# The first Fourier input, its matrices and a mask kept in memory that both layers' programs share

**Profiler page.** How to read it: one execution, slowest core, us unless ns; L and a number is a source line. 1 busy time by engine, 2 the same in 40 slices (tenths; PEclk the granted TensorE clock), 3 DMA queues, 4 the chain that set the end, 5 groups by cost and what they waited for, 6 DMA issues and landing times. The chain is left out here.

```text
span 3606.5 us, 59523 instructions; the slowest of 8 cores (3584.4 to 3606.5 us)
## 1 busy us (share of the span) xinstructions
PE 3461.8 (96%) x18184; PEld 1686.1 (47%) x18184; DVE 2222.9 (62%) x4104; ACT 1404.0 (39%) x2458; POOL 1012.6 (28%) x996
## 2 busy tenths in 40 slices
PE   6999999999999999999999878999999999999996
PEld 3444444444444444444444438744444444444443
DVE  2356456646655755655674646686675868677675
ACT  3233433323433433343342225645363534535352
POOL 1000244522202211211220020233635434363642
PEclk9999999999999999999999988999999999999998
DMA  9895667686766776878786549756657676665754
GB/s 214 157 247 194 233 229 231 230 280 230 236 239 214 242 251 234 260 228 252 235 245 218 189 169 291 252 205 199 240 181 245 207 239 224 205 236 181 246 200 151
DMA packets 231042, 807.90 MB, mean 224 GB/s; under 512 B 19536, under 2 KB 89808, under 8 KB 188240
## 3 DMA queue, kind: packets, MB, share of 16 engines
q1 hardware_dynamic: 169696, 625.98, 52.1%
q0 software_dynamic: 61040, 178.12, 17.1%
HBM read 680.12 MB, written 162.53 MB: 234 GB/s over the span
## 5 line engine op out<-in xcount | busy, mean ns | idle before, releaser
L450 PE MATMUL bk<-s_hT,s_ring 128*128 128x512 bf16 x5760 | 1260.0, 381 | 14.4 <-DMA s_ring<-wb_in 6.2
L450 PEld LDWEIGHTS bk<-s_hT,s_ring 128*128 128x128 bf16 x5760 | 563.0, 98 | 698.7 <-issue 29.6
L478 PE MATMUL bk<-s_ring,s_YG 128*128 128x512 bf16 x1792 | 389.1, 379 | 0.0
L1335 PE MATMUL bk<-s_hA,s_ringb 128*128 128x512 bf16 x1536 | 343.2, 379 | 0.0
L1481 ACT ACTIVATE s_SA<-bk 128x512 f32<-128x512 f32 x320 | 186.5, 597 | 390.5 <-PE bk L1359 182.8
L843 DVE TENSOR_TENSOR s_xr<-bk,s_xr 128x512 f32<-128x512 f32 x128 | 87.2, 690 | 349.2 <-PE bk L478 316.3
L478 PEld LDWEIGHTS bk<-s_ring,s_YG 128*128 128x128 bf16 x1792 | 174.5, 98 | 208.6
L582 ACT ACTIVATE s_YG<-bk 128x512 bf16<-128x512 f32 x256 | 152.8, 597 | 297.1 <-PE bk L450 297.1
L1335 PE MATMUL bk<-s_S,s_ringb 128*128 128x512 bf16 x1152 | 260.4, 379 | 0.9 <-DVE s_SA L1596 0.9
L1789 POOL TENSOR_SCALAR s_VN<-s_VR,s_rstd 128x256 bf16<-128x256 f32 x128 | 136.9, 1084 | 340.0 <-DVE s_rstd L46 340.0
L1335 PEld LDWEIGHTS bk<-s_hA,s_ringb 128*128 128x128 bf16 x1536 | 148.2, 98 | 178.2 <-issue 3.8
(11 more groups left out here) (187 smaller groups left out, 5130.2 us busy)
## 6 DMA issues: line engine op xcount, KB each, us to landing
s_ring<-wb_in SPq DMA_DIRECT2D x168, 1024.0 KB, 7.4
s_ringb<-WU SPq DMA_DIRECT2D x336, 512.0 KB, 4.7
s_ring<-wb_out SPq DMA_DIRECT2D x60, 1024.0 KB, 6.0
s_xr<-x SPq DMA_DIRECT2D x68, 512.0 KB, 8.5
s_ring<-wb_df SPq DMA_DIRECT2D x32, 1024.0 KB, 14.1
X<-s_xr POOLq DMA_DIRECT2D x64, 512.0 KB, 4.3
s_xn<-x SPq DMA_DIRECT2D x14, 2048.0 KB, 14.7
WU<-s_wp POOLq DMA_DIRECT2D x24, 896.0 KB, 5.7
```

The costliest lines, as they stand in the source:

```text
L450: ins = e.matmul(out=bank(*key)[:], lhsT=sv[:, k, ec * 128:(ec + 1) * 128], rhs=h[:, k, :], start=(k == 0), stop=(k == 7))
L478: ins = e.matmul(out=bank("out", j, m)[:], lhsT=Y[:, ek, r * 128:(r + 1) * 128], rhs=sv[:, ek % 4, hf * 512:(hf + 1) * 512], start=(ek == ...
L1335: ins = e.matmul(out=bank(kind, p, P, q)[:], lhsT=lhsT, rhs=rhs, start=(k == 0 and P in FIRST), stop=(k == 3), skip_group_check=P not in F ...
```

**Timings so far.**

| | us |
|---|---|
| time, 3 runs | 3625.78 median (3610.33, 3625.78, 4049.52) |
| profiled execution | 3608.3, span of its slowest core 3606.5 |
| spans of the 8 cores | 3584.4 to 3606.5 |
| busy on the slowest core | TensorE 3461.8 (96%), VectorE 2222.9, ScalarE 1404.0, GpSimd 1012.6 |

**Computes.**

```python
def even_layer(x, g, w_in, conv_w, pool_w, pool_scale, w_out):
    h = rmsnorm(x, g)
    p = jnp.einsum('bsd,de->bse', h, w_in)      # width 6144: convolution and pooling mixers with gates
...
    return x + jnp.einsum('bse,ed->bsd', y, w_out)

def odd_layer(x, g, w_in, sgu_norm_g, sgu_ws, sgu_bs, fnet_w, w_out):
    h = rmsnorm(x, g)
    p = jnp.einsum('bsd,de->bse', h, w_in)
    c_u, c_v, c_z, d_f, d_z = jnp.split(p, ODD_SPLITS, axis=-1)
    y_c = chunked_sgu(c_u, c_v, sgu_norm_g, sgu_ws, sgu_bs) * jax.nn.silu(c_z)
    y_d = fourier_mixer(d_f, fnet_w) * jax.nn.silu(d_z)
    y = jnp.concatenate([y_c, y_d], axis=-1)
    return x + jnp.einsum('bse,ed->bsd', y, w_out)

def fourier_mixer(f, w_grp):
    bsz, s, _ = f.shape
    f32 = f.astype(jnp.float32).reshape(bsz, s, 4, 256)
    spec = jnp.real(jnp.fft.fft2(f32, axes=(1, 3), norm='ortho'))
    y = jnp.einsum('bsgc,gcd->bsgd', spec, w_grp.astype(jnp.float32))
    return y.reshape(bsz, s, 1024)
```

**Change tried.**

`early`, 4 MB of on-chip memory, is set aside for both programs. In the first it holds `xn`, `hT` and `wp`, in the second F's first buffer (`Ft[0]`), and later `hA` and four of the seven ring buffers. `MAb`, `MC0` and the mask `msk` are also kept for both, and the first program loads them. At its end, the first program's SP queue loads 96 of the 128 partitions of F's first buffer when the scatters of all units but the last are done, and the other 32 when the last unit's (`f_last`) are. `MCt` is zeroed in four pieces with two semaphores, and each load into it waits for its own.

```diff
--- before.py
+++ after.py
@@ -49,6 +49,7 @@
 NRING = 5
 NRINGB = 7
 NUNIT = 42
+NTASK = 24
 KINDS = ("cv", "dz", "cz", "cu")
 KCOL = {"cu": 0, "cv": 1024, "cz": 2048, "dz": 4096}
 STORED = ("P1", "P2", "P6", "P5", "P7", "P4", "P3")
@@ -161,6 +162,17 @@
         def sbt(ph, name, shape, dt):
             return ph.enter_context(nc.sbuf_tensor("s_" + name, shape, dt))
 
+        early = sbt(st, "early", [128, NB, 256], BF16)
+        earlyv = early[:].rearrange("p b c -> p (b c)")
+        Fv = Fs.rearrange("(a b) c -> a b c", b=NB)
+        f_in = sems("fa_f_in", 2)
+        EARLY = 96
+        MAb = sbt(st, "MAb", [128, 128], BF16)
+        MC0 = sbt(st, "MC0", [128, 2, 128], BF16)
+        msk = sbt(st, "msk", [128, 6], F32)
+        msk_in = sem("fa_msk_in")
+        ma_in = sem("fa_ma_in")
+
         with ExitStack() as ph:
             ring = [sbt(ph, "ring%d" % i, [128, 4096], BF16) for i in range(NRING)]
             g0r = sbt(ph, "g0r", [128, D], F32)
@@ -174,13 +186,13 @@
             invt = sbt(ph, "invt", [128, 128], F32)
             beta = sbt(ph, "beta", [128, 1], F32)
             idx = sbt(ph, "idx", [128, NTILE], I32)
-            xn = sbt(ph, "xn", [128, 4, D], F32)
+            xn = earlyv[:, 0:8192].bitcast(F32).rearrange("p (r d) -> p r d", r=4)
             junk = sbt(ph, "junk", [128, D], BF16)
             ss = [sbt(ph, "ss%d" % i, [128, 4], F32) for i in range(2)]
             rs = [sbt(ph, "rs%d" % i, [128, 4], F32) for i in range(2)]
             rt_ = [sbt(ph, "rtmp%d" % i, [128, 4], F32) for i in range(2)]
             hb = [sbt(ph, "hb%d" % i, [128, D], BF16) for i in range(4)]
-            hT = sbt(ph, "hT", [128, 8, 512], BF16)
+            hT = earlyv[:, 8192:12288].rearrange("p (k t) -> p k t", k=8)
             Ue = [sbt(ph, "Ue%d" % i, [128, 8, 514], BF16) for i in range(2)]
             Ve = [sbt(ph, "Ve%d" % i, [128, 8, 528], BF16) for i in range(2)]
             YG = [sbt(ph, "YG%d" % i, [128, 16, 512], BF16) for i in range(2)]
@@ -191,7 +203,7 @@
             e8 = sbt(ph, "e8", [128, 8], F32)
             xr = [sbt(ph, "xr%d" % i, [128, D], F32) for i in range(4)]
             HF = sbt(ph, "HF", [128, 8192], BF16)
-            wp = sbt(ph, "wp", [128, 8, 512], BF16)
+            wp = earlyv[:, 12288:16384].rearrange("p (o c) -> p o c", o=8)
             wf = sbt(ph, "wf", [128, 2, 256], F32)
             wt = sbt(ph, "wt", [128, 2, 128], F32)
             h1T = HF[:, 0:4096].rearrange("p (k t) -> p k t", k=8)
@@ -228,6 +240,7 @@
             x1_out = sems("l0_x1_out", 4)
             ht_out = sem("l0_ht_out")
             f_out = sem("l0_f_out")
+            f_last = sem("l0_f_last")
             cast_out = sem("l0_cast_out")
             wp_in = sem("l0_wp_in")
             wf_in = sem("l0_wf_in")
@@ -335,6 +348,8 @@
                                      (g1r, g1_d.partition_broadcast(128))):
                         e.dma_start(out=dst[:], in_=src).then_inc(const_in, 16)
 
+                    e.dma_start(out=msk[:], in_=msk_d).then_inc(msk_in, 16)
+
                     def load_x(i):
                         e.wait_ge(h_done, 4 if i == 2 else 4 * i)
                         e.dma_start(out=xn[:], in_=x_d[i * 512:(i + 1) * 512, :].rearrange("(r p) d -> p r d", p=128)
@@ -404,6 +419,17 @@
                             w += 1
                         if i <= NU:
                             load_xr(i - 1)
+                    e.wait_ge(*full("ab", NU - 1, 7))
+                    e.wait_ge(h_done, 4 * NU)
+                    e.wait_ge(unit_out, 16 * NTASK)
+                    e.wait_ge(f_out, 16 * 4 * (NU - 1))
+                    for q in range(4):
+                        e.dma_start(out=early[0:EARLY, q * 16:(q + 1) * 16, :], in_=Fv[0:EARLY, q * 16:(q + 1) * 16, 0:256]
+                                    ).then_inc(f_in[0], 16)
+                    e.wait_ge(f_last, 16 * 4)
+                    for q in range(4):
+                        e.dma_start(out=early[EARLY:128, q * 16:(q + 1) * 16, :], in_=Fv[EARLY:128, q * 16:(q + 1) * 16, 0:256]
+                                    ).then_inc(f_in[0], 16)
 
                 @block.tensor
                 def _(e):
@@ -923,6 +949,8 @@
                     for w in range(7, NW0):
                         if is_cast(w):
                             cast_w(w)
+                    e.dma_start(out=MAb[:], in_=MA_d).then_inc(ma_in, 16)
+                    e.dma_start(out=MC0[:].rearrange("p q n -> p (q n)"), in_=MC0_d).then_inc(ma_in, 16)
                     ncast = 0
                     chp = Chain(chainp)
                     loads_done = [0, 0]
@@ -997,7 +1025,7 @@
                             e.wait_ge(*evd("df", j, r))
                             e.wait_ge(*evd("df", j, 4 + r))
                             e.indirect_dma_start(out=Fs, out_offset=bass.IndirectOffsetOnAxis(ap=idx[:, j * 4 + r:j * 4 + r + 1], axis=0),
-                                                 in_=FS[:, r, :], in_offset=None).then_inc(f_out, 16)
+                                                 in_=FS[:, r, :], in_offset=None).then_inc(f_last if j == NU - 1 else f_out, 16)
 
                     store_x1(0)
                     for i in range(2, NU + 2):
@@ -1027,14 +1055,12 @@
                     for r in range(4):
                         e.wait_ge(x1_out[r], 16 * NU)
                     e.wait_ge(ht_out, 16 * NU)
-                    e.wait_ge(f_out, 16 * 4 * NU)
+                    e.wait_ge(f_out, 16 * 4 * (NU - 1))
+                    e.wait_ge(f_last, 16 * 4)
                     e.wait_ge(cast_out, 16 * ncast)
                     e.wait_ge(unit_out, 16 * len(TASKS))
 
         with ExitStack() as ph:
-            MAb = sbt(ph, "MAb", [128, 128], BF16)
-            MC0 = sbt(ph, "MC0", [128, 2, 128], BF16)
-            msk = sbt(ph, "msk", [128, 6], F32)
             rot = sbt(ph, "rot", [128, 2, 63], F32)
             wsT = sbt(ph, "wsT", [128, 512], BF16)
             sgug = sbt(ph, "sgug", [128, 8], F32)
@@ -1046,13 +1072,14 @@
             rtmp = sbt(ph, "rtmp", [128, 2, 16], F32)
             Pt1 = sbt(ph, "Pt1", [128, 8, 512], BF16)
             with ExitStack() as ov:
-                Ft = [sbt(ov, "Ft%d" % i, [128, NB, 256], BF16) for i in range(2)]
+                Ft = [early, sbt(ov, "Ft1", [128, NB, 256], BF16)]
                 MCt = sbt(ov, "MCt", [128, 2, NJ, 2, 128], BF16)
                 TT = sbt(ov, "TT", [128, 128, 128], BF16)
                 PQ = sbt(ov, "PQ", [128, 2, NT], BF16)
 
-            hA = sbt(ph, "hA", [128, 2, 8, 512], BF16)
-            ring = [sbt(ph, "ringb%d" % i, [128, 4, 512], BF16) for i in range(NRINGB)]
+            hA = earlyv[:, 0:8192].rearrange("p (b k t) -> p b k t", b=2, k=8)
+            ring = [earlyv[:, 8192 + i * 2048:10240 + i * 2048].rearrange("p (k c) -> p k c", k=4) for i in range(4)]
+            ring += [sbt(ph, "ringb%d" % i, [128, 4, 512], BF16)[:] for i in range(4, NRINGB)]
             S1 = sbt(ph, "S1", [128, 4, 512], BF16)
             S2 = sbt(ph, "S2", [128, 4, 512], BF16)
             S4 = sbt(ph, "S4", [128, 4, 512], BF16)
@@ -1083,11 +1110,8 @@
             def xq(b, r):
                 return xq1[:, r, :] if b else xq0[:, r, :]
 
-            msk_in = sem("fa_msk_in")
-            ma_in = sem("fa_ma_in")
             mc_in = sems("fa_mc_in", 2)
-            f_in = sems("fa_f_in", 2)
-            mc_zero = sem("fa_mc_zero")
+            mc_zero = sems("fa_mc_zero", 2)
             pq_out = sem("fa_pq_out")
             rot_done = sem("fa_rot_done")
 
@@ -1103,8 +1127,6 @@
                 order.extend(fa_tiles(g))
                 order.extend(c_tiles(g))
             number(order)
-
-            Fv = Fs.rearrange("(a b) c -> a b c", b=NB)
 
             def on_act(*key):
                 return POS[key][0] % 2 == 1
@@ -1185,12 +1207,10 @@
                             e.dma_start(out=Ft[g % 2][:, q * 16:(q + 1) * 16, :],
                                         in_=Fv[:, q * 16:(q + 1) * 16, g * 256:(g + 1) * 256]).then_inc(f_in[g % 2], 16)
 
-                    load_f(0)
-                    e.dma_start(out=msk[:], in_=msk_d).then_inc(msk_in, 16)
                     mcv = MCt[:].rearrange("p a j q n -> p a (j q n)")
-                    e.wait_ge(mc_zero, 2)
                     for q in range(2):
                         for ab in range(2):
+                            e.wait_ge(mc_zero[ab], q + 1)
                             e.dma_start(out=mcv[ab::2, ab, q * 8192:(q + 1) * 8192],
                                         in_=MCs[ab * 64:(ab + 1) * 64, q * 8192:(q + 1) * 8192]).then_inc(mc_in[q], 16)
                     for g in range(1, NG):
@@ -1224,7 +1244,7 @@
                             key, _ = unit(n - NRINGB)
                             e.wait_ge(*full(*key, 3))
                         _, u = unit(n)
-                        e.dma_start(out=ring[n % NRINGB][:].rearrange("p k c -> p (k c)"), in_=WU[u]
```

(13 more changed lines are left out.)

**Predicted.** The prediction took TensorE to hold both layers, pausing only at the program change. The profiled 3608 us less 15 was put at about 3598 to 3600 beside the median; it predicted 3600 us, range 3584 to 3618.

**Effect.** Change in run time: -0.38%.

| | before | changed |
|---|---|---|
| undisturbed runs of the same call, us | 3608.5 to 3630.3 | 3598.4 to 3603.7 |
| ratio, with its 95% interval | | 0.9962 [0.9944, 0.998] |
| profiled execution, us | 3608.3 | 3598.35 |
| mean span of the 8 cores in that execution | 3595.1 | 3590.9 |

The ratio is 13.7 us of about 3613, the interval 7 to 20 us. The medians of all 14 runs (3614.42 and 3776.03) compare nothing: eight runs of the changed kernel had a die at a lower clock.

The account below looks back on a forecast made before the run.

Parts of the forecast that it names:

- the last quarter: End of first program: F's last 1 MB waits for the last scatter, about 2149 us, then about 3 to issue, 3 to land.
- The start of the first Fourier pass: At the program change on TensorE: first Fourier matmul near 2156 us instead of 2171, 15 us gained.
- the program change: Between the two layers' programs: pushed back by the last quarter's issues, it should be over by 2153 to 2154 us.
- The zeroing: Start of second program: table zeroed in quarters, its first half lands by about 2167 us, before the first Fourier pass ends.
- The 4 MB that left this stretch should keep the gain whole, perhaps adding 2 us: Behind the first Fourier pass, where the first result's store took 17.30 us: the 15 us stay whole, perhaps 2 more.
- The time: Whole kernel: 3600 us, range 3584 to 3618, chance 0.96 of within 2%.
- The way to a slower kernel: At the program change: early loads hold last scatters and program change; all 20 us of load in front gives about 3632 us.

**Why the prediction was right in its time, and where two of its steps failed.**

**The main cause.** TensorE stood idle at the change of programs, from the even layer's program to the odd layer's, until the first 4 MB of F were read back. Reading three quarters of them while the last matmuls of the even layer still ran, and the last quarter before the program ended, cut that idle time from 29.5 to 14.7 us (mean of the eight cores). With the load put back to the second program, and all else of the change kept, the idle time was 28.2 us and the ratio to the kernel before 1.0006 [0.9994, 1.0018]; the changed kernel measured 0.9962 [0.9944, 0.998].

**The start of the first Fourier pass: right, and for the reason given.** I expected to gain 15 us there and the traces show 14.8. The parts were off and made up for each other: the last quarter could be asked for at 2147.5 us (2149 expected), took 1.90 us to issue (3 expected) and was there 6.7 us after its last issue (3 expected), while the program change ran beside it. That TensorE started at 2155.88 us where I had said 2156 is partly luck: the forecast was for core 4, the row is of core 2, and the even layer happened to end within 1 us on both (2141.5 and 2140.5). With the buffer loaded whole after the last scatter the pass started at 24.5 us after the even layer's last matmul, not at 14.7, so the split is worth 9.8 of the 14.8.

**The zeroing: this step failed.** I had counted the zeroing of the table in quarters as a help for the table's load, and seen only that the table would be there before the first pass was over. It was. But VectorE also empties the banks of that pass. Before, its zeroing (6.88 us) ran inside the long wait for F and cost nothing; with F 15 us earlier the same engine's second piece lies inside the pass, and TensorE waited 5.1 to 6.2 us for it on every core, until 2.06 to 2.07 us after that piece was over. With that piece given to GpSimd and the first half's pieces done first, the pass took 16.20 us without a stop on core 2 (at most 2.0 us of one elsewhere), and the pass behind it, with the table (c pass), started at 34.0 us instead of 38.4.

**"The 4 MB that left this stretch should keep the gain whole, perhaps adding 2 us": this step failed.** I counted on the odd layer's products to start 15 us earlier too, after four Fourier passes (0 to 3), each with its c pass, and on a shorter store of the first result. Of 14.8 us at the first pass, 8.2 are left one pass later and 5.2 (standard error 1.2) at the odd layer's first product. The loss of 9.6 us goes by the starts of the passes: 6.6 in the first pass (the wait for VectorE, and about 1.1 for slower copies), 1.2 in c pass 1, 1.4 in Fourier pass 2, 1.2 in c pass 2, and 0.8 won back in between. The store took no less: 16.6 to 20.8 us on the seven cores where the chain shows it, and 16.6 to 18.8 before. The slower copies were in no term of the sum: the shared buffer was allocated at another offset modulo 256 bytes than the tile that VectorE writes beside TensorE's strided reads, and each copy took 0.98 instead of 0.70 us in the two passes that read it. With 224 bytes of padding, which bring both tiles to the same offset again, they took 0.70, and those two passes and the c pass behind the second were 1.1 to 1.2 us shorter each; for that c pass the cause is not shown, as it took 15.7 us, not 16.4, with the buffer loaded whole and the copies just as slow. The 1.2 us of c pass 1 come in the pass that waits for the store of the first result; no run takes them apart.

**The time: right, in part by luck.** I said 3600, range 3584 to 3618, and within 2%; the undisturbed runs gave 3598.4 to 3603.7. My sum doesn't give 3600: 3608 less 15 is 3593, and the median of three runs before, 3626, less 15 is 3611. The point of the ratio, 13.7 us, happens to match my 15, but the traces account for 5.2 at the end of the stage. The rest did not get shorter: the even layer's last matmul ended at 2131.0 us before and at 2132.1 with the change (means of eight cores), and the odd layer's part took 1299 to 1302 us on every core both times. The mean span of the cores fell by 4.2 us (3595.1 to 3590.9) in the two profiled executions. A comparison with other calls settles nothing: over its undisturbed runs the changed kernel had a mean span of 3593.2 us, and the kernel before 3600.6 in one other call and 3594.0 in another. The interval of the ratio, 7 to 20 us, starts just above what the traces account for; a true gain nearer 5 to 8 us than 14 is likelier, but not shown. So the total was near by a gain of the right origin, of which well over half was lost again before the odd layer, and by a measurement that leaves room for both.

**The way to a slower kernel came only in small.** The fear was that the early reads would hold the last scatter and with it the program change. They do: from the issue of the last scatter to the loads behind it 5.1 us passed (mean of eight cores), and 3.2 in the kernel with the buffer loaded whole, which has no early reads; VectorE's first work in the second program began 12.7 us after the even layer's last matmul instead of 10.3. These 2 us are inside the 14.7 of the first pass and far less than the 9.8 that the split saves.

**What to carry to other kernels.**

When a long wait is shortened, list what ran hidden inside it on every engine that the next stage needs: here VectorE's zeroing was free for as long as TensorE waited 30 us, and cost 5 to 6 us when it waited 15. Before moving that work to another engine, see what is queued behind it: on GpSimd the same zeroing held up the table and, in the same queue, the next buffer of F. And after any change of memory layout compare the durations of instructions that weren't touched; when passes differ only in the buffer they read and a mean differs between them, pad the buffer and look whether the mean follows, as it did here (0.98 to 0.70 us).

**What the runs showed of the hardware that I had not expected.**

- VectorE's copies from the banks (128x512 f32 to bf16, written 8 bytes in every 256) took 0.98 us or 0.70 us (means) only by where two tiles began. It was 0.98 where the tile that TensorE read at a stride of 256 bytes began 128 bytes past a multiple of 256 and the written tile at 160, and 0.70 where both were at the same (160 before, 128 with the padding). ScalarE's copies of the same shape stayed at 0.60 us in the third pass (pass 2). In the first pass they were slow too: 1.05 us in the kernel with the load put back to the second program, 0.64 in the changed kernel, and 0.60 with the padding; why only there stays open. The Trainium skill, page "SBUF — State Buffer", section "🔬 SBUF: two separate sides", says that within the engine side only the pair of ports shared by VectorE and GpSimd causes contention. This case's runs differ: in pass 2 GpSimd had no work on tiles at all, only stores to issue, and the padding alone changed the time. The measurement decides. How the offset acts was not tried beyond these values.
- GpSimd's zeroing takes 6.98 us for two pieces when no Fourier pass runs beside it, 10.1 to 10.4 us in the changed kernel, 23.0 to 23.6 us for three pieces and 26 to 27 us for four, most of which fall into the passes. Spans on GpSimd are rough, but TensorE's wait for the table (6.4 us with four pieces, core 2) and the late issue of the next load bear these out. What slows it wasn't isolated.
- VectorE's second piece began 0.8 to 4.1 us after its first was over, with nothing waited for that the profile shows; with the load put back it was 0.80 us on every core. The cause stays open, and so does what the gap costs: TensorE's longest stop, 6.2 us, was on the core with the shortest gap, 0.81 us, whose VectorE started its first piece only after the first Fourier matmul.
